# Prompt attention of a two-layer hybrid encoder: query blocks taken 3, then 2 and 0, then 1, instead of 1, then 2 and 0, then 3

### What is the reference?

```python
def _fox_prompt(q, k, v, logf):
    scale = d ** -0.5
    c_t = jnp.transpose(jnp.cumsum(logf, axis=1), (0, 2, 1))
    def block(args):                      # one block of 128 queries
        qi, cqi, pi = args
        sc = jnp.einsum('bqhd,bkhd->bhqk', qi, k, preferred_element_type=jnp.float32) * scale
        sc = sc + cqi[..., None] - c_t[:, :, None, :]
        sc = jnp.where(kpos[None, :] <= pi[:, None], sc, -jnp.inf)
        p = jax.nn.softmax(sc, axis=-1)
        return jnp.einsum('bhqk,bkhd->bqhd', p.astype(v.dtype), v)
    o = lax.map(block, (qb, cqb, qpos))
```

### What was edited?

The three units of a pair are taken in the order block 3, blocks 2 and 0, block 1. The pipeline, the banks of the scores and the work done between the steps stay where they are by step number, so each step now meets a unit of another size.

```diff
-FOX_PARTS = ((1,), (2, 0), (3,))
+FOX_PARTS = ((3,), (2, 0), (1,))
 FOX_S = ((4, 5), (6, 0))
 FOX_T = (7, 3)
```

### What does the profiler show before the change?

How to read it: one execution, slowest core, us unless ns; L and a number is a source line. 1 busy time by engine, 2 the same in 40 slices (tenths; PEclk the granted TensorE clock), 3 DMA queues, 4 the chain that set the end, 5 groups by cost and what they waited for, 6 DMA issues and landing times.

```text
span 1561.6 us, 28303 instructions
## 1 busy us (share of the span) xinstructions
PE 1540.5 (99%) x9860; PEld 1345.1 (86%) x9860; DVE 1056.8 (68%) x1801; ACT 660.7 (42%) x1234; POOL 408.9 (26%) x513
## 2 busy tenths in 40 slices
PE   8999999999999999999999999999999999999998
PEld 6878896789999999999878788867899999999997
DVE  4445447449988888788644553674599888888884
ACT  4224337336544444444333233472465444444441
POOL 1113210004433333333112140100144333333330
PEclk9999999999999999999999999999999999999999
DMA  7213436531322222222332225464223222222221
GB/s 234 82 56 86 140 136 237 201 92 55 111 88 84 83 87 85 81 81 67 94 94 68 73 82 171 156 232 175 71 82 95 81 81 81 81 82 87 86 73 68
DMA packets 116972, 163.81 MB, mean 105 GB/s; under 512 B 28049, under 2 KB 80401, under 8 KB 112802
## 3 DMA queue, kind: packets, MB, share of 16 engines
q1 hardware_dynamic: 116752, 162.75, 33.1%
q10 hardware_dynamic: 146, 0.07, 0.0%
HBM read 152.91 MB, written 9.63 MB: 104 GB/s over the span
## 4 chain that ended last, share of the span: by engine, by line
PE 92%; DVE 4%; issue 1%; ACT 1%; DMA 1%; POOL 0%; DVEq 0%; POOLq 0%; SPq 0%; ACTq 0%
PE bank L2222 88%; PE bank L2284 4%; DVE pf L1881 0%; DMA raw<-in_w_gate 0%; DVE pf L1894 0%; DVE xn L1569 0%; DVE x L2005 0%; DMA raw<-in_w_in 0%; DVE wlo L1531 0%; DVE gulo L1541 0%; DVE wlo L1537 0%; POOLq L1109 0%; POOL s L1107 0%; ACT xn L1215 0%; DVE gpad L2086 0%
## 5 line engine op out<-in xcount | busy, mean ns | idle before, releaser
L2222 PE MATMUL bank<-whi,hhi 128*128 128x512 f32 x560 | 225.9, 403 | 0.9 <-DVE hlo L1541 0.6
L2222 PE MATMUL bank<-whi,hlo 128*128 128x512 f32 x560 | 219.5, 392 | 0.0
L2222 PE MATMUL bank<-wlo,hhi 128*128 128x512 f32 x560 | 219.0, 391 | 0.0
L2222 PE MATMUL bank<-hhi,whi 128*128 128x320 f32 x640 | 198.8, 311 | 0.8 <-DVE hlo L1541 0.8
L2222 PE MATMUL bank<-hhi,wlo 128*128 128x320 f32 x640 | 197.9, 309 | 0.0
L2222 PE MATMUL bank<-hlo,whi 128*128 128x320 f32 x640 | 197.7, 309 | 0.0
L2222 PE MATMUL bank<-whi,guhi 128*128 128x512 f32 x440 | 172.5, 392 | 3.5 <-DVE gulo L1541 3.5
L2222 PE MATMUL bank<-wlo,guhi 128*128 128x512 f32 x440 | 172.0, 391 | 0.0
L2222 PE MATMUL bank<-whi,gulo 128*128 128x512 f32 x440 | 171.8, 391 | 0.0
L1517 DVE TENSOR_TENSOR wlo<-raw,whi 128x1024 fp32r<-128x1024 f32 x80 | 100.1, 1251 | 99.3 <-ACT whi L1142 98.0
L2005 DVE TENSOR_TENSOR x<-x,bank 128x512 f32<-128x512 f32 x220 | 142.6, 680 | 28.9 <-PE bank L2222 28.3
(11 more groups left out here) (306 smaller groups left out, 3502.1 us busy)
## 6 DMA issues: line engine op xcount, KB each, us to landing
raw<-in_w_in SPq DMA_DIRECT2D x52, 512.0 KB, 3.9
raw<-in_w_gate SPq DMA_DIRECT2D x44, 512.0 KB, 3.8
raw<-in_w_down SPq DMA_DIRECT2D x44, 512.0 KB, 3.5
raw<-in_w_up SPq DMA_DIRECT2D x24, 512.0 KB, 3.7
vb<-in_cache_fox_v SPq DMA_DIRECT2D x10, 1024.0 KB, 5.6
gains<-in_w_up SPq DMA_DIRECT2D x20, 512.0 KB, 3.7
raw<-in_w_out SPq DMA_DIRECT2D x16, 512.0 KB, 4.7
bcr<-scr_p SPq DMA_DIRECT2D x8, 512.0 KB, 5.6
```

The source lines that it names most:

```text
L2222: return pe.matmul(out, lhsT=lhsT, rhs=rhs, start=start, stop=stop, skip_group_check=True)
```

### What were the times without the change?

| | |
|---|---|
| median of 3 runs | 1563.01 us (1562.04 to 1563.19) |
| profiled execution, its own time | 1563.4 us |
| its span in the trace | 1561.6 us |
| TensorE busy | 1540.5 us, 99% |
| VectorE busy | 1056.8 us, 68% |
| ScalarE busy | 660.7 us, 42% |
| granted TensorE clock | 0.999 |
| share of the chain that ended last | PE 92%, DVE 4% |

### What was predicted before the run?

TensorE was taken to bound the attention loop, its work unchanged, so only waits could move. 1.0 + 0.5 - 0.4 us, twice, gave about 2 us more: 1565.0 us, range 1562.5 to 1567.2.

### Did it help?

New time over old: 1.0025, so close to no change.

The kernel with the new order takes 1567.01 us in the median (1564.54 to 1569.39), against 1563.15 us for the kernel before in the same comparison. The ratio is 1.0025, with a 95% interval of 1.0017 to 1.0033: slower, by about 3.9 us. One of the eleven executions of the kernel before took 5359.12 us; the median does not feel it, and its cause is not known. The profiled execution took 1568.22 us; its span is 1566.3 us.

What follows compares the result with a forecast made beforehand.

Steps and rivals of the forecast that it cites:

- a change within 0.2%: Whole kernel: the outcome counted as same, given chance 0.70, against 0.25 slower and 0.05 faster.
- Its price for more than 0.2%: Whole kernel: 1567 us if both added waits are at once somewhat larger, or ScalarE falls behind too.
- the two added waits: TensorE's waits at the loop's start, plus 1.0 us a layer, and in the third pair, plus 0.5 us.
- the steady gain: Steady attention loop: each wait shrinks by some 0.2 us; two of them give back 0.4 us a layer.
- ScalarE did not fall behind: Attention loop: ScalarE falling behind too was one way to be slower by more than 0.2%, 1567 us; no separate chance.
- Start of the loop: First transposes wait for longer maxima and scaling, and 0.2 us for bank 3: plus 1.0 us a layer.
- Third pair (step 8): Wait behind VectorE's two output splits grows, with a short TensorE step behind: about 0.8 against 0.3 us, plus 0.5.
- Steady waits: Transposes of a pair's third step wait about 2.5 instead of 2.7 us from the last score; two save 0.4 us.
- VectorE's total load is the bound: Experiments' rival, attention loop: a wait taken away comes back further on, kernel stays at 1567 us; no chance given.
- ScalarE was late: Experiments' rival for step 8: ScalarE has fallen behind, so the wait of 1.0 us stays; no chance given.

Runs made afterwards that it cites:

- all three edits: Pairs 0 and 3 in the old order, pairs 1 and 2 in the new, split in step 8, against the kernel before: 1563.26 us, ratio 0.9997.

### Why was the prediction right, and where its sum was off?

The prediction said 1565.0 us, or about 2 us more than before, in a range of 1562.5 to 1567.2. Measured were 1567.01 us, 3.9 us (0.25%) more than the kernel before in the same comparison. The direction and the mechanism were right. The size was half of what came, and the time lies only 0.19 us inside the range, which is luck as much as judgement. The prediction gave the larger chance to a change within 0.2%; the median lies beyond that line, and the interval (0.17 to 0.33%) reaches to both sides of it. Its price for more than 0.2%, 1567 us, was met, but not by its condition: of the two added waits one was larger than forecast, the steady gain was smaller, ScalarE did not fall behind, and a wait came that it had not named.

The main cause: the order changes no work of TensorE, which is busy for 1540.5 us before and 1540.9 us after. It changes which unit meets which other work, and so how long TensorE stands still for VectorE. From the first score product of the attention to a fixed product behind it, 60.51 us became 62.47 us in the first layer and 62.45 us in the second. Call this growth the excess; twice 1.95 us is as much as the medians differ by. Its parts below are read from the starts of TensorE's instructions, with the same stretch free of a wait taken off. A step is one turn of TensorE's pipeline, in which it computes the scores of one unit and transposes those of two units earlier. Per layer:

- **Start of the loop: predicted +1.0 us, measured +1.02.** VectorE comes late to the first maxima, behind the convolution. With the large unit first, maxima and scaling take longer, and TensorE waits 0.51 us for the first transposes and 0.21 us more for a PSUM bank that holds a gate product; by the starts 0.65 and 0.37 us, where the prediction had 0.8 and 0.2, so that two misses cancel. With the first pair alone put back to the old order, the excess of a layer fell from 1.96 to 0.57 us. That takes in the wait in the second pair (0.33 us), which went too; how the start's cost divides between the late maxima and the bank was read from the trace and not tried apart.
- **Third pair (step 8): predicted +0.5 us, measured +0.69.** VectorE splits two outputs (1.48 and 0.68 us) in step 6. With the new order it works without a pause from 243.81 to 250.22 us, and reaches the maxima of step 7 and the scaling behind them late. Where TensorE had the large unit's scores to compute before it needed that scaling, it now has the small unit's, and it waits 1.02 us instead of the 0.34 us of the old order one step later (1.19 instead of 0.50 by the starts). With the larger split moved two steps on, the wait fell to 0.17 us and the excess of a layer from 1.96 to 1.09 us.
- **Steady waits: predicted -0.4 us for two, measured -0.20.** They did shrink, to 0.16 and 0.17 us idle, or 0.33 each by the starts against 0.50 and 0.36. The prediction took the three old waits for 0.3 us each. But 0.3 is the longest of them: the last was 0.19 us idle, since TensorE had other transposes ahead of it. With the split moved, all three were 0.33 us, 0.37 less together than the 1.36 of the old order; that is the steady loop of the new order by itself.
- **End of the loop: not predicted, measured +0.43.** This is the term that the sum left out: it stopped at the last unit. The first scores of the new tokens' second batch need the bank that VectorE frees with its first small minimum (L1951). Between the two score products TensorE has the last unit's values to multiply. These took 1.09 us when the large unit came last and 0.66 us with the small one, and TensorE now waits 0.36 us. With the last pair alone put back, this wait went, but another grew in its place (0.63 us idle in step 12), and the excess stayed at 1.94 us. So the cause of the wait is shown, but no run shows that its cost can be won back.

Together 1.02 + 0.69 - 0.20 + 0.43 = 1.94 us a layer, of 1.96 measured. With the first and last pairs put back and the split moved, while the two middle pairs kept the new order, the excess was -0.29 us and the kernel took 1563.26 us, a ratio of 0.9997 (0.9988 to 1.0005) to before. By the prices the first pair and the split account for all of that. So the steady loop does not suffer from the new order; its start, its end and the split do. That VectorE's total load is the bound is refuted by the same runs, since waits taken away at the start and in step 8 did not return. That ScalarE was late is refuted by its exponentials, done at about 247.5 us for a scaling at 249.42.

The Trainium skill states in "DVE: scalar operands, raw-bit mode, write accounting and state across instructions", section "Flops that outlive an instruction", that VectorE's queue is one in-order queue. The trace agrees: behind the two splits the maxima of step 7 started at 247.81 us, though their scores and masks had been done at 247.02. Moved two steps on, the larger split still stood in front of maxima (253.41 us, without a pause), but there it cost TensorE nothing.

### What carries over to other kernels?

In a software pipeline whose steps have unequal sizes, price every step on its own: what the waiting engine still has to do between handing over and needing the answer, against what the other engine has in its queue by then. A reordering that keeps the steady state as it is can still lose at the fill, at the drain and wherever a one-off job stands in a queue; tie such one-off jobs to a step by what surrounds them, not by its number. To compare two traces, measure between instructions that both have, outside the part that changed: here that gave 0.01 to 0.02 us between the two layers, where executions of the kernel before spread over 5.3 us (1561.31 to 1566.61).

### What did the runs show of the hardware?

A wait of TensorE costs more than the idle time that is shown for it: by the starts 0.50 us for 0.34, 1.19 for 1.02, 0.33 for 0.16 or 0.17, so some 0.14 to 0.17 us more where masks or transposes stood ahead of it, but only 0.07 us more (0.43 for 0.36) behind value products. The Trainium skill says in "TensorE: Matmul & The Clock Gate", section "Step-by-step: what each phase is for", that in a stream the drain of one product overlaps the fill of the next, while an isolated one can't hide its drain. These numbers go the same way but don't test it, since the ends of products in the trace are modelled and only the starts are measured.

TensorE's granted clock can fall to the lower of its levels, 1.2 GHz instead of 2.4, behind a short pause, in some traces and not in others. Stretches of the run with the split moved, and then of the run with the first pair put back (length, busy PE, PEld, DVE, ACT, POOL, granted clock, DMA share, GB/s):

```profile
770.00:772.00 2.00, 0.28 (x2) 0.01 (x1) 1.87 (x6) 1.47 (x2) 0.00 (x0) 1.00 0.01 3
772.00:775.00 3.00, 2.95 (x9) 2.39 (x10) 1.86 (x2) 0.00 (x0) 0.00 (x0) 0.68 0.01 3
775.00:778.00 3.00, 3.00 (x11) 2.37 (x11) 0.69 (x1) 0.00 (x0) 0.00 (x0) 0.75 0.92 245
```
```profile
770.00:772.00 2.00, 1.14 (x5) 0.97 (x6) 2.00 (x3) 0.66 (x1) 0.00 (x0) 1.00 0.00 0
772.00:775.00 3.00, 3.00 (x15) 2.48 (x14) 1.36 (x2) 0.00 (x0) 0.00 (x0) 1.00 0.38 37
```

In the first, 9 and 11 products fit in 3 us where 15 did in the second. The pause ahead is the same in all six traces, 1.76 or 1.77 us in which TensorE waits for VectorE (L1541); the clock fell behind it in two of them, those with the split moved, and stayed in the other four. This lies far from the attention, at the end of the first layer. Between the two passages it cost 1.5 us (713.62 us against 712.09 in the two runs above) and 1.7 us in the run with all three edits (713.75 against 712.06 before), as much as one of the causes studied here. That is why the runs were judged by the passage and not by the time of single executions. Whether the moved split makes this fall likelier is not shown; one trace of each kernel can't tell. But the executions of one and the same kernel differ too: of the 29 of the kernel before, the six with a mean granted clock of 1.000 had spans of 1559.5 to 1560.6 us, the seven with 0.997 spans of 1563.2 to 1564.7.
